# Refilling split-weight rooms one piece later, and taking a head's maxima before the former head's join

### What is the reference?

```python
for blk in range(S // Q_BLOCK):                      # 2 blocks of 128 queries, 8 heads
    ...
    sc = jnp.einsum('bqhcd,bkhcd->bhcqk', qb, kb).astype(f32) * scale   # two scores (c) a head
    sc = jnp.where(mask, sc, -jnp.inf)
    pr = jax.nn.softmax(sc, axis=-1)
    attn = (pr[:, :, 0] - lam * pr[:, :, 1]).astype(vb.dtype)
    outs.append(jnp.einsum('bhqk,bkhe->bqhe', attn, vb))
...
def _sqrelu_mlp(x, w_up, w_down):
    return jnp.square(jax.nn.relu(x @ w_up)) @ w_down
```

### What does the change do?

An item that ends the use of a room is held in `last_use`, and goes to `released` only when the next one comes, or when a product needs a split that isn't in the list yet (`split_wanted`). In the differential attention `diff_scores` of head i is called before `join` of head i - 1.

```diff
-    loads, splits, released = [], [], []
+    loads, splits, released, last_use = [], [], [], []
...
     def release(item):
-        released.append((item.on("pe"),))
+
+
+        if last_use:
+            released.append(last_use.pop())
+        last_use.append((item.on("pe"),))
         advance()
+
+    def split_wanted(n):
+
+        if len(splits) <= n and last_use:
+            released.append(last_use.pop())
+            advance()
...
             begun[0] = max(begun[0], b.at[j] + 1)
             advance()
+            split_wanted(b.at[j])
...
+            if i < len(heads):
+                scored[i] = diff_scores(*heads[i])
             if 0 <= i - 1 < len(heads):
                 joined[i - 1] = join(*scored.pop(i - 1), heads[i - 1][0])
-            if i < len(heads):
-                scored[i] = diff_scores(*heads[i])
```

### Where does the old version spend its time?

How to read it: one execution, slowest core, us unless ns; L and a number is a source line. 1 busy time by engine, 2 the same in 40 slices (tenths; PEclk the granted TensorE clock), 3 DMA queues, 4 the chain that set the end, 5 groups by cost and what they waited for, 6 DMA issues and landing times.

```text
span 1316.1 us, 18714 instructions
## 1 busy us (share of the span) xinstructions
PE 1246.2 (95%) x7425; PEld 1069.1 (81%) x7425; DVE 786.2 (60%) x1242; ACT 655.0 (50%) x1025; POOL 85.6 (7%) x134
## 2 busy tenths in 40 slices
PE   7999999997999999999998999999799779999997
PEld 7999998585777799988786998887576467998875
DVE  5565554377666756544667665537676447665455
ACT  6454434454554645443655554435465436554434
POOL 3000001031000000000100000001003210000000
PEclk9999999898999999999999999999898789999999
DMA  8675555262334647655755555647453226556542
GB/s 233 180 235 164 186 180 150 82 195 80 97 121 154 205 138 231 194 181 162 237 179 172 188 184 179 214 151 206 144 193 109 83 64 208 177 172 206 185 141 81
DMA packets 112615, 218.52 MB, mean 166 GB/s; under 512 B 7314, under 2 KB 12450, under 8 KB 112400
## 3 DMA queue, kind: packets, MB, share of 16 engines
q1 hardware_dynamic: 111248, 214.62, 51.6%
q0 software_dynamic: 1280, 2.71, 1.4%
HBM read 216.22 MB, written 1.08 MB: 165 GB/s over the span
## 4 chain that ended last, share of the span: by engine, by line
PE 79%; DVE 9%; ACT 5%; issue 3%; DMA 2%; POOL 1%; DVEq 0%; POOLq 0%; SPq 0%; ACTq 0%
PE bank L1728 25%; PE bank L1730 25%; PE bank L1729 25%; DVE weights_lo L2013 3%; PE bank L1739 2%; ACT weights_hi L1844 2%; ACT prob L1985 1%; ACT prob L1918 1%; DMA weights_raw<-in_ple_w_proj 1%; ACT squares L1863 1%; PE bank L1818 1%; DVE h L2071 1%; DVE row L2031 1%; DVE prob L2341 1%; DMA h<-in_x 0%
## 5 line engine op out<-in xcount | busy, mean ns | idle before, releaser
L2013 DVE TENSOR_TENSOR weights_lo<-weights_raw,weights_hi 128x1024 fp32r<-128x1024 f32 (+1 forms) x396 | 468.4, 1198 | 327.2 <-ACT weights_hi L1844 326.2
L1844 ACT ACTIVATE weights_hi<-weights_raw 128x1024 fp32r<-128x1024 f32 (+1 forms) x396 | 402.3, 1033 | 320.6 <-PE bank L1730 284.8
L1728 PE MATMUL bank<-x_t_hi,weights_hi 128*128 128x256 f32 (+1 forms) x1088 | 309.8, 285 | 1.8 <-DVE weights_lo L2013 1.8
L1730 PE MATMUL bank<-x_t_hi,weights_lo 128*128 128x256 f32 (+1 forms) x1088 | 307.6, 283 | 0.0
L1729 PE MATMUL bank<-x_t_lo,weights_hi 128*128 128x256 f32 (+1 forms) x1088 | 307.2, 282 | 0.0
L1728 PE MATMUL bank<-weights_hi,x_t_hi 128*128 128x512 f32 (+3 forms) x584 | 242.6, 415 | 24.0 <-DVE weights_lo L2013 17.3
L1729 PE MATMUL bank<-weights_lo,x_t_hi 128*128 128x512 f32 (+3 forms) x584 | 232.5, 398 | 0.0
L1730 PE MATMUL bank<-weights_hi,x_t_lo 128*128 128x512 f32 (+3 forms) x584 | 231.0, 396 | 0.0
L1728 PEld LDWEIGHTS bank<-x_t_hi,weights_hi 128*128 128x128 f32 x1088 | 205.4, 189 | 2.7 <-DVE weights_lo L2013 2.2
L1729 PEld LDWEIGHTS bank<-x_t_lo,weights_hi 128*128 128x128 f32 x1088 | 205.8, 189 | 0.1
L1730 PEld LDWEIGHTS bank<-x_t_hi,weights_lo 128*128 128x128 f32 x1088 | 205.2, 189 | 0.0
(11 more groups left out here) (300 smaller groups left out, 1320.4 us busy)
## 6 DMA issues: line engine op xcount, KB each, us to landing
weights_raw<-in_ffn_w_in SPq DMA_DIRECT2D x80, 512.0 KB, 4.6
weights_raw<-in_f_w_up SPq DMA_DIRECT2D x64, 512.0 KB, 4.2
weights_raw<-in_f_w_down SPq DMA_DIRECT2D x64, 512.0 KB, 4.7
weights_raw<-in_ffn_w_out SPq DMA_DIRECT2D x44, 512.0 KB, 4.6
weights_raw<-in_w_in SPq DMA_DIRECT2D x32, 512.0 KB, 3.8
weights_raw<-in_b_w_qkv SPq DMA_DIRECT2D x24, 512.0 KB, 4.7
weights_raw<-in_a_w_in SPq DMA_DIRECT2D x16, 512.0 KB, 5.1
weights_raw<-in_ple_w_gate SPq DMA_DIRECT2D x16, 512.0 KB, 4.4
```

What stands on the lines that cost most here:

```text
L1728: pe.matmul(it.to, sh, mh, start=it.first and i == 0, stop=False)
L1730: last = pe.matmul(it.to, sl, mh, start=False, stop=it.last and end)
L1844: act.activation(it.hi, it.source, ACT.Copy).then_inc(signal["split.act"], 1)
L2013: dve.tensor_tensor(it.lo, it.source, it.hi.bitcast(F32), ALU.subtract).then_inc(signal["split.dve"], 1)
```

### What were the times without the change?

| what | before |
|---|---|
| time, median of 3 runs | 1312.46 us |
| profiled execution, its own time | 1317.88 us |
| span of the profiled execution | 1316.1 us |
| granted TensorE clock, mean of the span | 0.976 |
| TensorE busy | 1246.2 us (95%) |
| VectorE busy | 786.2 us (60%) |
| ScalarE busy | 655.0 us (50%) |
| one split of a full piece: ScalarE, VectorE (mean) | 1.03 us, 1.20 us |

### Faster or slower?

New time over old: 1.0144, so slower.

The change makes the kernel slower: 1332.46 us (median of four runs, 1328.32 to 1333.42) against 1311.48 us for the kernel before in the same comparison. The ratio is 1.0144, with a 95% interval of 1.0124 to 1.0164.

A forecast was written before the change was run, and what follows sets the result against it. The prediction took TensorE to bound the kernel. From 1312.5 us it took off 4 us for the attention and added 0 for the later splits and earlier results together, giving 1308.5 us, in a range of 1301 to 1317 us.

The forecast's parts named there:

- the later split counts for nothing in the long products: Long matrix products: TensorE never idle; a split moved from five to four pieces ahead (1.03 us ScalarE, 1.20 us VectorE) costs nothing.
- the later split and the earlier results cancel where stages meet: Stage handovers, 19.1 us in 11 waits: old results leave earlier, the split arrives later; together zero, give or take 4 us.
- one piece later: Weight splits with six rooms: each moves from five pieces ahead to four, well within four pieces of 12 matmuls or more.
- the attention gains 4 us, in its second group of eight heads: Differential attention: maxima found before the join's reciprocal gain 4 us, shown in the second group, hidden beside weight products.
- The 0.6 us for each head, times eight: Second group of eight heads: each head about 0.6 us sooner, half of a 1.20 us stretch; 4.8 us at most.
- The strongest way to the other side: Stage handovers: 11 weight waits each 0.8 us longer, attention gains only 2 us, 1319 us; slower by over 0.3%: chance 0.21.

### Why was the prediction wrong?

The prediction was 1308.5 us, faster; the kernel took 1332.46 us. The main cause: 18 of the 396 splits of weights (a split writes a piece's high part on ScalarE and its low part on VectorE, into one of six rooms) were pushed from 2 to 6 products ahead of their use to directly in front of it. At six of them, where stages meet, ScalarE and VectorE still had other work in front in their lists, and TensorE waited, 19.7 us together. With only these 18 splits held back in the otherwise unchanged kernel it took 1341.66 us against 1313.76 us; with the whole change, but these 18 (and eleven others) let go earlier, it took 1301.96 us.

**That the later split counts for nothing in the long products: right.** Inside a stage TensorE stays busy for 33.00 of 33.00 us. With the 18 let go earlier and 342 other splits still later than before, the kernel took 1301.96 us, not more than the attention's new order alone (1306.58 us).

**That the later split and the earlier results cancel where stages meet, zero give or take 4 us: wrong, and this is the step that failed.** The room change alone cost 26.6 us (1340.37 against 1313.76 us). The prediction took "one piece later" as four pieces ahead in place of five everywhere. That holds while pieces are used up and let go in turn. At the start and at the end of a stage the kernel takes up to six pieces through the first tile before any piece is let go by the last tile. There all six rooms are in use at once. The sixth room is the one whose release the change holds back, and only `split_wanted` lets it go, in the line before the product. The lead, counted in the list of items, is zero products there, not four pieces. The diff pointed to this: the line `split_wanted` is for the case that a product comes and its split isn't listed, and the prediction didn't ask how often that happens.

**The price of such a split** is not only its own 1.03 us and 1.20 us but what stands ahead of it. At the second gated MLP it stood behind a table load of 1.28 us, a SiLU, a turned operand and two squares; its room had been free for 10.7 us, and TensorE waited 4.32 us. At the other twelve of the 18 it cost at most 0.4 us; at the one of them that was read in the trace, the two engines had the split done 1.5 us before TensorE came to it (570.77 and 572.30 us). In all, the waits for weights rose from 19.1 us in 11 waits to 41.0 us in 19.

**That the attention gains 4 us, in its second group of eight heads, while the gain beside weight products is hidden: the sign was right, the place wrong and the size too small.** With its new order alone the kernel took 1306.58 us against 1313.76 us, 7.2 us less. ScalarE did lose idle time in front of exponentials, 23.2 us before and 15.5 us then. But the larger part came in the first group, beside the weight products: between the same two products TensorE took 17.80 us there in place of 22.04 us, 4.2 us less, and 1.2 us less over the second group. The longer of the two waits of the scores for maxima, 1.75 us, lay in the first group too. The weight products hid little there, because TensorE was busy for only 16.98 of 22.00 us before. The 0.6 us for each head, times eight, was put in for a group that gave 1.2 us in all. The two parts together, 26.6 - 7.2 = 19.4 us, come to about what the whole change cost, 21.0 us by the medians.

**The strongest way to the other side** had the right place, the waits for weights, and the wrong form: 11 waits longer by 0.8 us each, 1319 us. What came was eight more waits, four of them 3.7 to 4.3 us.

**Part of the 26.6 us isn't waiting.** In the profile of the room change alone, TensorE's idle time is 15.7 us longer than before and its busy time 10.1 us longer (1256.3 against 1246.2 us), with the same number of instructions. Behind two long waits of the kernel after, the granted clock was at its lower level, as the last section shows; that the whole 10.1 us is made of this was not added up.

### What carries over to other kernels?

When a buffer is handed back later, look for the places where all buffers are in use at once, at the ends of stages above all: there a delay of one step takes the whole lead. A request that is put in an in-order engine's list at the moment of need waits for everything in front of it, so count how many uses of the consumer stand between the request and the need, for each request, and look at the zeros before the mean. Of the zeros those count where the engine still has other work in front: here six of 18. A safety line in a diff ("if it isn't there yet, ask for it now") tells where to look.

### What did the runs show of the hardware?

Two long waits cost TensorE more than their length here. In the kernel after, the wait of 4.32 us at 445.51 us was followed by matmuls that started 0.43 us apart in place of 0.23 us, up to 448.66 us. The timeline of TensorE there, and the windows around it:

```profile
446.10 0.63 PE L1741 MATMUL bank<-weights_lo,x_t_hi 128*128 128x512 f32 x1
446.53 0.63 PE L1742 MATMUL bank<-weights_hi,x_t_lo 128*128 128x512 f32 x1
...
449.20 0.40 PE L1740 MATMUL bank<-weights_hi,x_t_hi 128*128 128x512 f32 x1
449.44 0.39 PE L1741 MATMUL bank<-weights_lo,x_t_hi 128*128 128x512 f32 x1
```

```profile
441.00:445.50 4.50, 0.20 (x2) 0.00 (x0) 2.20 (x4) 2.87 (x6) 0.56 (x1) 0.99 0.67 263
445.50:449.00 3.50, 3.49 (x9) 2.77 (x10) 0.00 (x0) 0.00 (x0) 0.00 (x0) 0.52 0.54 153
449.00:452.00 3.00, 3.00 (x15) 2.44 (x14) 0.75 (x1) 1.52 (x2) 0.00 (x0) 1.00 0.01 2
...
933.50:937.00 3.50, 3.50 (x11) 2.71 (x10) 1.66 (x4) 0.72 (x2) 0.15 (x1) 0.51 0.41 145
```

The granted clock was 0.52 in the stretch behind the wait, close to 1.2 GHz, and 1.00, which is 2.4 GHz, in the next. From the start at 445.51 us to the one at 448.66 us seven steps took 3.15 us, where 7 x 0.23 = 1.6 us are usual: 1.5 us on top of the 4.32 us. After the wait of 3.71 us that ended at 932.31 us the first matmuls still ran at the full clock, and the clock was 0.51 from 933.5 us to 937 us.

The Trainium skill gives the two levels in "TensorE: Matmul & The Clock Gate", section "What's actually happening", as 1.2 GHz for an idle and 2.4 GHz for a busy array. The clocks of 0.52 and 1.00 in these windows agree.
